# Layer-norm mean on ScalarE, a reordered VectorE tile loop, and the samples' key products behind the outputs

### What does this kernel compute?

```python
S_new = jnp.exp(b_last)[..., None] * S + jnp.einsum('bhsk,bhsv->bhkv', kb * jnp.exp(b_last - b), vb)
...
merged = jax.nn.sigmoid(mg_a) * p_a + jax.nn.sigmoid(mg_b) * p_b
y = jnp.einsum('btd,de->bte', merged, w_out)
z = (DEEPNORM_ALPHA * x + y).astype(f32)
mu = jnp.mean(z, axis=-1, keepdims=True)
zc = z - mu
var = jnp.mean(zc * zc, axis=-1, keepdims=True)
out = zc * lax.rsqrt(var + NORM_EPS) * ln_g.astype(f32) + ln_b.astype(f32)
```

### Which lines change?

In the last stage the mean leaves VectorE: ScalarE scales the row sum by -1/1024 before its square sum. VectorE's order of a tile becomes z, bias of the tile before, g. For the 17th tile the bias is done on VectorE for all 1024 columns, and ScalarE and GpSimd have no part in it. In the HGRN steps `pe_late` (in every fourth step the samples' key products; else nothing) moves behind the outputs.

```diff
--- before.py
+++ after.py
@@ -334,7 +334,8 @@
             r0 = ti * 128
             m = min(128, TT - r0)
             e.wait_ge(y_dve.s, y_dve.at(ti))
-            e.wait_ge(y_pool.s, y_pool.at(ti))
+            if ti < ntile - 1:
+                e.wait_ge(y_pool.s, y_pool.at(ti))
             e.dma_start(out=y_d[r0:r0 + m, :], in_=yt[ti % 6][0:m, :]).then_inc(
                 st_y[ti % 6].s, st_y[ti % 6].up(ti, by=16))
         for i in range(6):
@@ -468,7 +469,7 @@
                 e.dma_start(out=wo[:].rearrange("p c t -> p (c t)"), in_=wo_d).then_inc(
                     ld_wo.s, ld_wo.up(by=16))
         e.wait_ge(ld_lnb.s, ld_lnb.at())
-        for ti in range(ntile):
+        for ti in range(ntile - 1):
             m = min(128, TT - ti * 128)
             y = yt[ti % 6]
             e.wait_ge(norm_act.s, norm_act.at(ti, "x"))
@@ -622,9 +623,9 @@
         pe_fm(e, st, "r", 0)
         pe_fm(e, st, "r", 1)
         pe_mid(e, s)
-        pe_late(e, s)
         for h in range(p.nh):
             pe_output(e, p, h)
+        pe_late(e, s)
 
     def pe_ga(e, b):
         n = BLK if b < 4 else NS
@@ -988,7 +989,13 @@
         for ti in range(ntile):
             m = min(128, TT - ti * 128)
             r = rs2[ti % 4]
-            e.wait_ge(ln_dve.s, ln_dve.at(ti, "mean"))
+            e.wait_ge(z_dve.s, z_dve.at(ti))
+
+            if ti >= 4:
+                e.wait_ge(ln_dve.s, ln_dve.at(ti - 4, "g"))
+            e.activation(out=nm[ti % 4][0:m, :], in_=zs[ti % 4][0:m, :], func=AF.Copy, scale=-1.0 / D).then_inc(
+                norm_act.s, norm_act.up(ti, "mean"))
+            e.wait_ge(norm_act.s, norm_act.at(ti, "mean"))
 
             if ti > 0:
                 e.wait_ge(norm_act.s, norm_act.at(ti - 1, "sq"))
@@ -1002,6 +1009,8 @@
             e.wait_ge(norm_act.s, norm_act.at(ti, "ln"))
             e.activation(out=r[0:m, :], in_=r[0:m, :], func=AF.Exp, scale=-0.5).then_inc(
                 norm_act.s, norm_act.up(ti, "rstd"))
+            if ti == ntile - 1:
+                continue
             e.wait_ge(norm_act.s, norm_act.at(ti, "rstd"))
             e.wait_ge(ln_dve.s, ln_dve.at(ti, "g"))
             y = yt[ti % 6]
@@ -1434,31 +1443,26 @@
             e.wait_ge(f2_done.s, f2_done.at(ti))
             e.scalar_tensor_tensor(x[0:m, :], (O, X)[ti % 2][0:m, :], 0.5 / ALPHA, x[0:m, :], op0=ALU.mult,
                                    op1=ALU.add, accum_out=zs[q][0:m, :]).then_inc(z_dve.s, z_dve.up(ti))
-            e.wait_ge(z_dve.s, z_dve.at(ti))
-
-            if ti >= 4:
-                e.wait_ge(norm_act.s, norm_act.at(ti - 4, "sq"))
-            e.tensor_scalar(nm[q][0:m, :], zs[q][0:m, :], -1.0 / D, None, op0=ALU.mult).then_inc(
-                ln_dve.s, ln_dve.up(ti, "mean"))
-            e.wait_ge(ln_dve.s, ln_dve.at(ti, "mean"))
+            if ti > 0:
+                dve_bias(e, ti - 1)
+            e.wait_ge(norm_act.s, norm_act.at(ti, "mean"))
 
             if ti >= 6:
                 e.wait_ge(st_y[ti % 6].s, st_y[ti % 6].at(ti - 6))
             e.scalar_tensor_tensor(y[0:m, :], x[0:m, :], nm[q][0:m, :], lng[0:m, :], op0=ALU.add,
                                    op1=ALU.mult).then_inc(ln_dve.s, ln_dve.up(ti, "g"))
-            if ti > 0:
-                dve_bias(e, ti - 1)
         dve_bias(e, ntile - 1)
 
     def dve_bias(e, ti):
 
         m = min(128, TT - ti * 128)
         y = yt[ti % 6]
+        yd = YD if ti < ntile - 1 else D
         if ti == 0:
             e.wait_ge(ld_lnb.s, ld_lnb.at())
         e.wait_ge(ln_dve.s, ln_dve.at(ti, "g"))
         e.wait_ge(norm_act.s, norm_act.at(ti, "rstd"))
-        e.scalar_tensor_tensor(y[0:m, 0:YD], y[0:m, 0:YD], rs2[ti % 4][0:m, :], lnb[0:m, 0:YD], op0=ALU.mult,
+        e.scalar_tensor_tensor(y[0:m, 0:yd], y[0:m, 0:yd], rs2[ti % 4][0:m, :], lnb[0:m, 0:yd], op0=ALU.mult,
                                op1=ALU.add).then_inc(y_dve.s, y_dve.up(ti))
 
     with nc.Block() as block:
```

### Where does the old version spend its time?

How to read it: one execution, slowest core, us unless ns; L and a number is a source line. 1 busy time by engine, 2 the same in 40 slices (tenths; PEclk the granted TensorE clock), 3 DMA queues, 4 the chain that set the end, 5 groups by cost and what they waited for, 6 DMA issues and landing times.

```text
span 858.2 us, 18019 instructions; the slowest of 8 cores (853.4 to 858.2 us)
## 1 busy us (share of the span) xinstructions
PE 818.9 (95%) x5762; PEld 474.1 (55%) x5762; DVE 484.1 (56%) x958; ACT 456.6 (53%) x752; POOL 330.7 (39%) x365
## 2 busy tenths in 40 slices
PE   7999999999999999999999999899999999999993
PEld 2446565656566565556655656455555555555441
DVE  1346667666666678767767866833212122214997
ACT  2367476666566687668668677714111111113664
POOL 4033444444444456454445554623212221111333
PEclk9999999999999999999999999999999999999997
DMA  8972633625544525452732653251518220113633
GB/s 123 159 138 81 142 106 101 147 87 137 116 126 94 115 83 100 105 100 87 159 96 62 122 126 85 83 105 55 116 28 147 50 47 12 42 50 105 273 142 126
DMA packets 52330, 89.66 MB, mean 104 GB/s; under 512 B 29344, under 2 KB 34912, under 8 KB 51088
## 3 DMA queue, kind: packets, MB, share of 16 engines
q1 hardware_dynamic: 42704, 59.16, 22.6%
q0 software_dynamic: 9536, 29.36, 21.5%
HBM read 85.18 MB, written 26.28 MB: 130 GB/s over the span
## 4 chain that ended last, share of the span: by engine, by line
PE 80%; DVE 8%; issue 5%; DMA 3%; ACT 2%; DVEq 0%; POOLq 0%; SPq 0%; POOL 0%; ACTq 0%
PE R L666 28%; PE R L884 25%; PE R L678 13%; DVE xt L1435 2%; PE X L708 2%; PE O L723 2%; PE O L728 1%; DVE P L1285 1%; DMA kd<-keT 1%; PE O L900 1%; DVE S L1366 1%; DVE yt L1461 1%; PE R L692 1%; DMA xT<-xb 1%; DVE keT L1236 1%
## 5 line engine op out<-in xcount | busy, mean ns | idle before, releaser
L666 PE MATMUL R<-xT,wu 128*128 128x512 bf16 x1280 | 295.1, 382 | 1.3 <-DVE QI L1248 1.3
L666 PEld LDWEIGHTS R<-xT,wu 128*128 128x128 bf16 x1280 | 122.6, 98 | 137.9 <-issue 7.0
L678 PE MATMUL R<-wu,xT 128*128 128x256 bf16 x1024 | 121.9, 272 | 2.0 <-DVE S L1366 0.7
L480 POOL TENSOR_TENSOR G<-G,rst 128x512 f32<-128x512 f32 x64 | 87.2, 1380 | 94.5 <-ACT rst L1075 94.5
L884 PE MATMUL R<-xT,wu 128*128 128x413 bf16 (+1 forms) x640 | 120.8, 341 | 1.8 <-DVE S L1366 1.4
L884 PE MATMUL R<-onT,wu 128*128 128x413 bf16 (+1 forms) x640 | 118.7, 338 | 0.0
L457 POOL TENSOR_TENSOR mT<-m,thb 128x413 bf16<-128x413 f32 (+1 forms) x40 | 42.2, 1055 | 172.4 <-DVE thb L1424 172.4
L678 PEld LDWEIGHTS R<-wu,xT 128*128 128x128 bf16 x1024 | 97.3, 98 | 20.3 <-issue 7.3
L1420 DVE SCALAR_TENSOR_TENSOR m<-tha,R 128x413 f32<-128x413 bf16 (+1 forms) x40 | 23.4, 586 | 143.2 <-PE R L884 143.2
L1148 ACT ACTIVATE tha<-R 128x413 bf16<-128x413 f32 (+1 forms) x40 | 20.7, 518 | 145.7 <-PE R L884 145.7
L503 POOL TENSOR_TENSOR Sbf<-P,EbL 128x512 bf16<-128x512 f32 x64 | 65.8, 1036 | 68.5 <-DVE P L1285 65.1
(11 more groups left out here) (150 smaller groups left out, 1111.6 us busy)
## 6 DMA issues: line engine op xcount, KB each, us to landing
S<-s SPq DMA_DIRECT2D x32, 512.0 KB, 3.6
s<-S SPq DMA_DIRECT2D x32, 512.0 KB, 3.2
wu<-wh POOLq DMA_DIRECT2D x16, 512.0 KB, 7.4
wu<-fw POOLq DMA_DIRECT2D x8, 1024.0 KB, 9.8
xt<-xtok SPq DMA_DIRECT2D x16, 512.0 KB, 7.3
y<-yt SPq DMA_DIRECT2D x16, 512.0 KB, 2.6
wu<-wg POOLq DMA_DIRECT2D x12, 512.0 KB, 11.0
xT<-xb POOLq DMA_DIRECT2D x3, 1024.0 KB, 28.9
```

Of the source, the lines that this page charges most:

```text
L480: e.tensor_tensor(G[p.w2][:, j, :], G[p.w2][:, j, :], rst[:, 0 if p.gla else j, :], op=ALU.mult).then_inc(t1_pool.s, t1_pool.up(p.s, j))
L666: mm = e.matmul(bank, lhsT=wu[st.slot][:, col:col + 128], rhs=xT[:, c, st.t0:st.t0 + BLK], start=(c == 0), stop=(c == 7))
L678: mm = e.matmul(bank[:, j * 256:(j + 1) * 256], lhsT=xT[:, c, t0:t0 + 128], rhs=wu[st.slot][:, st.wv + c * 256:st.wv + (c + 1) * 256], sta ...
```

### What were the times without the change?

| what | value |
|---|---|
| time, median of 3 | 858.96 us (857.31 to 860.2) |
| profiled execution, time and span | 860.1 us, 858.2 us (slowest core; the others 853.4 and more) |
| TensorE, VectorE, ScalarE, GpSimd busy | 95%, 56%, 53%, 39% of the span |
| chain that ended last | TensorE 80%, VectorE 8%, issue 5%, DMA 3%, ScalarE 2% |
| last stage: TensorE's 16 products of each of the first tiles (L900, chain) | 3.45 to 3.47 us |
| last stage: start of z of the fifth and of the 17th tile (L1435, chain) | 802.53 and 848.31 us |
| last stage: mean of the 17th tile (L1441) starts, and the span ends | 849.62 and 858.2 us |
| TensorE's waits before HGRN key products, for s_kb (L795 for L1340) | 6.0 us in 4, the longest 1.6 |

### What was expected?

The prediction took VectorE to pace the last stage (3.82 us a tile, TensorE 3.45) and HGRN to gain on TensorE's chain. It summed 859 + 1 - 3 = 857, leaned to 856.5 us, 8 times in 10 within 849.5 to 860.

### Did it help?

The kernel now needs 0.99% more time.

After the change the kernel takes 867.37 us (865.44 to 868.49), the kernel before 859.58 us in the same comparison: ratio 1.0099 (95% interval 1.0076 to 1.0122), about 8 us slower. The medians are of all executions, a few of which ran several per cent slower than the rest of the same kernel (896.85 us of the kernel before here); the ratios leave these out, and without it the kernel before has 858.96 us. The profiled execution took 865.44 us; its cores span 859.5 to 863.6 us.

A forecast was written before the change was run, and what follows sets the result against it.

The forecast's parts named there:

- the outputs fill half of that wait; the keys still wait for VectorE: HGRN steps: outputs (0.84 us) moved into the key products' 1.61 us wait; four steps save 0.8 each, about 3 us.
- the same collision: Last stage: g runs long (1.64 or 1.38 us) while GpSimd's sum runs, as if waiting; 1.09 us is left.
- a loop of 4.0 us: Last stage: GpSimd's sum 1.26, bias 0.74, g 1.09, ScalarE's right half 0.72 and handovers 0.2 go round in 4.0 us.
- 2 was said: Last stage: the 4.0 us loop against 3.82 over some 15 tiles costs about 2 us, with the first tiles better.
- 0.9 was said: 17th tile's tail: loses ScalarE's 0.72 us and GpSimd's sum for a longer bias, about 0.9 us less.
- +1: Last stage as a whole, loop cost and shorter tail together: 1 us longer.
- The rival in which the bias slips in ahead of GpSimd's sum: Last stage: TensorE's 3.45 us a tile would set the pace, time near 849 us; no chance of its own given.
- the HGRN gain: HGRN steps: moving the outputs ahead of the key products saves about 3 us on TensorE's chain.

### Why was the prediction wrong?

**The main cause.** The prediction was 856.5 us with faster as the likeliest outcome; the kernel took 867.37, some 8 us more than the 859.58 before. The move of the samples' key products behind the outputs caused it: with that move alone the kernel took 868.19 us, with the last stage alone changed 860.56 us (ratio 1.0009, interval 0.9997 to 1.0021).

**The step that failed.** The prediction said that in HGRN "the outputs fill half of that wait; the keys still wait for VectorE", worth 3 us. It took the time at which VectorE has the keys ready as fixed. But the outputs also release GpSimd's two products QI (2.55 us in all). Moved ahead, the outputs start QI just before VectorE's copies for the keys, and the copies stretched from 0.17 to 1.24 us and from 0.48 to 1.49, each up to the end of one of GpSimd's products. The key products waited 9.7 us in their four steps instead of 6.0; where 0.8 us a step was to be saved, the stretch from the outer products to the next step went from 3.36 to 4.60 us in the second of the four. With QI held until the keys were written, and all else as after the change, the copies took 0.17 and 0.48 us again, the keys' wait fell from 2.79 to 0.71 us, and the kernel took 861.44 us. The Trainium skill, page "SBUF — State Buffer", section "Who interferes with whom", names the rule: VectorE and GpSimd share a pair of SBUF ports as an exclusive lock, and copies, casts and tensor-scalar operations of VectorE can be among those that need it. These durations agree with it; whether these copies ran in a mode that needs the second port, no run here shows. The prediction had read the same collision out of the last stage, and did not look for it in the other place that the change touched.

**The clock's part.** The wait went from 1.6 to 2.79 us in three of the four steps, and behind it TensorE ran slower: in the second step the next 16 products took 5.15 us instead of 3.62, at a granted clock of 0.70 instead of 1.00, so that part of them ran at the lower of its two levels (1.2 GHz against 2.4). Products at over 0.28 us followed 22 of the 32 key steps (8 cores by 4), before 11. With the wait filled by 12 extra products, keys as late as ever, the 16 took no more than 3.63 us in all 32 and the kernel took 863.18 us, 4.2 less; but that also took away the falls that the kernel before has. Counted by steps, 11 more falls on 8 cores, at some 1.7 us each (mostly 5.3 us instead of 3.62), are about 2.3 us a core, by estimate; the longer waits are 3.7. Together they are 6.0 of the 6.4 us by which the last stage starts later. The prediction had no term for the clock, though a wait was at its centre.

**What held.** In the last stage the prediction forecast a loop of 4.0 us (GpSimd's sum, then the bias that waits for it, then g, then ScalarE's half); it measured 3.97, with the bias at 1.71 us instead of 0.74. That it comes so close is partly luck: the prediction took g at 1.09 us, which is what is left of it when it has waited, and the bias behind the sum at 0.74; in the loop g took 1.27, no longer hit, and the bias ended 0.56 us behind the sum, and the two errors cancel. From the first tile's z to the 17th's it cost 2.5 us (61.23 before, 63.74 after), where 2 was said. The tail behind that saved 2.1 us (9.97 to 7.83), where 0.9 was said. Only 0.6 of it is what was priced, the shorter work behind z (6.07 to 5.48 us to the end of the last computation); the other 1.5 had no term in the sum: in the kernel before, GpSimd's program came to its end 3.7 us after its last sum, later than the stores, and that ended the span. So the stage came out at +0.4 instead of +1. The rival in which the bias slips in ahead of GpSimd's sum, for 849 us, did not happen: the sum started 0.11 us ahead of the bias in nearly every tile. It would not have paid either: where the bias did come 0.17 us ahead, for the 14th tile, g ran into the sum and took 2.29 us, and the next z came 4.02 us later instead of 3.97.

**What the HGRN gain would have been without the collision.** Not 3 us either. With QI held until the keys were written, the kernel took 861.44 us, not under the kernel before; by the traces the next wait took the gain: TensorE, now earlier, waited 2.4 to 7.9 us a core for the DMA that transposes the prompt's keys, 1.5 to 2.6 before. Only on the cores with few of these waits did the span fall, to 850.6 us at best; with 7.3 us of them and more it was 856.1 to 860.0. What makes that DMA late there was not tried and stays open.

### What carries over to other kernels?

When an instruction is moved earlier, list all that it releases on the other engines, not only what it waited behind: here the outputs released GpSimd's product onto VectorE's copies, which the moved instruction needed. A row whose duration changes with its neighbour on another engine (g at 1.64 or 1.38 us by how far GpSimd's sum ran into it) is a wait in disguise; look for the same pair of engines wherever the change shifts time. And price a wait of TensorE as the wait and the products behind it, since those can run at the lower clock.

### What was not expected of the hardware?

A cast of 128x32 elements, 0.17 us alone, took 1.24 us beside a GpSimd product of 128x512, and is recorded as busy, not as waiting: VectorE's busy time rose from 484.1 to 498.4 us, by this and by the bias of the last stage, though the change takes work off it. And a TensorE wait of 1.6 us was followed by slower products in some steps of the same trace and not in others, one of 2.79 us in 22 of 24 steps.
